# Memory queries of a decoder layer: 68 stationary columns at once, or 64 and 4 apart on halves and quarters of the TensorE array

## The chip, the cores and the metric

The kernel runs on all 8 cores of one Trainium2 chip. Each core computes 64 of the 512 output tokens, with no exchange between cores. The metric is the device time in microseconds of the slowest core.

## What is computed

One layer of a decoder with three blocks, each followed by a layer norm of `ALPHA * x + block(x)`. The change lies between the first norm and the second block, the cross-attention into 256 memory tokens:

```python
mix = jnp.concatenate([fox_out, diff_out, dil_out], axis=2).reshape(B, S, MIX_W) @ w_o[l]
x = layer_norm(ALPHA * x + mix, ln1_g[l], ln1_b[l])
x = layer_norm(ALPHA * x + memory_cross_attention(x, mem, w_mq[l], w_mkv[l], w_mo[l]), ln2_g[l], ln2_b[l])

def memory_cross_attention(x, mem, w_q, w_kv, w_o):
    q = (x @ w_q).reshape(B, S, MEM_HEADS, MEM_HEAD_DIM)
    ...
```

`w_q` is 1024 x 1024 in float32. The product `x @ w_q` gives the memory queries.

## The kernel before, in words

**Tokens.** A core needs 66 tokens up to the third block: its own 64 and two before them, the halo of a causal convolution of width 3 (`OWN` = 64, `HALO` = 2, `NQ` = 66). Two more columns carry the gain and the bias of the first norm (`NX` = 68).

**The weights as a stream.** All weight matrices come from HBM as units of 512 KB (128 x 1024 floats), 130 or so in a fixed order, issued by SyncE into 13 ring slots and a few more (`extra`, later `prob_rows` and `forget_rows`). A slot is loaded again when its unit is released. Most units are split by ScalarE (`w_hi`, line 1142) and VectorE (`w_lo`, line 1459) into two parts of a faster number format; the units of `mq` (the memory queries' weights, 8 units `n` of 128 rows each) and of `down` are used as they are, in plain float32. Each matmul of plain float32 is two instructions on TensorE, each with a weight load of its own: the trace counts 32 instructions for 16 matmuls.

**The order of the work.** Every engine has a list written out by hand, with semaphores between them. Around the change TensorE does this:

1. `turn_sums` (line 874) turns the un-normed sums to columns, 4 tiles of 128 features at a time. VectorE (`gain_pair`, line 1700) multiplies them by the norm's gain on the way from PSUM to `x1`, a pair of tiles at a time, and counts in `ln_out[0]`. `x1` is a part of `tab_rows`.
2. `project_native(n, h)` (line 867) multiplies `x1[:, n, :]`, 128 features by 68 columns, as the stationary operand with one half of unit `n` (512 columns) as the moving one, for `h = 0` and all `n`, then for `h = 1` and all `n`. The norm itself is not applied yet. The unit is released (`direct_used`) in the second round.
3. Meanwhile VectorE finds mean and variance (`moments`, line 1678), ScalarE the reciprocal root (`find_rstd`). `make_mix` (line 893) forms a 68 x 66 matrix `mix` from them on TensorE; VectorE keeps it (`keep_mix`, line 1689). It is the norm as a matrix: multiplied with 68 rows of queries it scales, subtracts the mean's share and adds the bias's share.
4. ScalarE copies a half of the queries from PSUM to `mq_rows`, a part of `bias_rows` (`copy_queries`, line 1298); TensorE multiplies it by `mix` (`turn_mixed`, line 881), which turns and norms at once, 4 matmuls for a half; ScalarE copies the result, scaled, to `act_t` in `act_flat` (`keep_queries`, line 1302). The first half goes this way amid the products of the second.
5. `x1` itself is turned back to rows, 8 transposes (line 915), which VectorE copies to `x1_rows` (line 1730).
6. `carry_back` (line 939) begins the memory attention: it waits for `mq_evac` 1, and at its fourth matmul for `mq_evac` 2.

The third block's `down` (line 1096) already puts its products in two column halves of the array: 64 stationary columns, with `h = 0` writing PSUM partitions 0 to 63 and `h = 1` partitions 64 to 127.

Of the kernel before, what the change touches and what calls it, by code (L numbers as in the profile page):

```python
# [24 lines left out]
ALU = mybir.AluOpType  # L25
ACT = mybir.ActivationFunctionType
# [49 lines left out]
N_COLS = COL_ONES + NQ  # L76
# [206 lines left out]
def build_layer(nc, stream, x_window, x_query, mem_rows, mem_cols, params, tables, last_norm, gate_sums, out):  # L283
# [8 lines left out]
    with ctx:  # L292
# [26 lines left out]
        act_t = act_flat[:, 0:KT * NQ].rearrange("p (k q) -> p k q", k=KT)  # L319
        sq = sb("sq", [P, DIFF // 2, NQ])  # L320
# [71 lines left out]
        mq_rows = bias_rows[0:NX, 0:D]  # L392
# [99 lines left out]
        mq_half_done = sem("mq_half_done")  # L492
# [151 lines left out]
        def _(pe):  # L644
# [218 lines left out]
            def project_native(n, h):  # L863
# [13 lines left out]
            def turn_mixed(rows, bank):  # L877

                pe.wait_ge(mix_ready, 1)
# [3 lines left out]
                return mm  # L883
# [5 lines left out]
            def make_mix():  # L889
# [3 lines left out]
                pe.matmul(ps[0:NX, MIX_BANK, 0:NQ], lift[:, :], rstd_diag[:, :], start=True, stop=True)\  # L893
# [9 lines left out]
            for h in range(2):  # L903
                for n in range(KT):
                    if h == 0:
                        pe.wait_ge(ln_out[0], n // 2 + 1)
                    project_native(n, h)
                    if h == 1 and n == 2:
                        make_mix()
                    if h == 1 and n == 4:  # L910
                        pe.wait_ge(mq_copied, 1)
                        turn_mixed(mq_rows[:, 0:512], MQ_T_BANKS[0]).then_inc(mq_turned, 1)
# [4 lines left out]
            pe.wait_ge(mq_copied, 2)  # L917
            turn_mixed(mq_rows[:, 512:D], MQ_T_BANKS[1]).then_inc(mq_turned, 1)
# [113 lines left out]
            pe.wait_ge(mix_ready, 2)  # L1032
# [96 lines left out]
        def _(act):  # L1129
# [163 lines left out]
            def copy_queries(h):  # L1293
                if h == 0:
                    act.wait_ge(mq_half_done, KT)
# [698 lines left out]
```

## Time and profile before

| what | value |
|---|---|
| median of 3 runs | 323.58 us (323.58 to 341.94) |
| the profiled execution, device time | 323.64 us |
| its span, first to last instruction, slowest core (core 3) | 321.7 us |
| around the span | 1.9 us |
| spans of the 8 cores | 319.5 to 321.7 us |
| granted TensorE clock, by core | 0.987 to 0.996 |
| TensorE matmul busy | 307.5 us, 96% |
| VectorE, ScalarE busy | 205.8 us, 171.7 us |
| bytes moved | 74.91 MB |

The profile is one execution on the core that took longest. A busy TensorE counts a matmul from its start to its modelled end; matmuls overlap, so their pitch (from one start to the next) is read from starts, and the share of the path from the chain of waits.

### The profile page before, as it was taken

How to read it: one execution, taken by the hardware profiler on the slowest of the kernel's cores; microseconds unless marked ns; L12 is line 12 of the kernel's file. 1: busy time of each engine (PE TensorE's matmuls, PEld its weight loads, DVE VectorE, ACT ScalarE, POOL GpSimd, SP SyncE). 2: the span in 40 equal slices, each digit the busy share in tenths (PEclk: the TensorE clock that was granted, in tenths of full speed). 3: DMA queues.
4: the chain of work that ended last, by engine and by line, in shares of the span. 5: the costliest groups of instructions: out<-in, count | busy, mean ns of one | idle time of the engine just before them, and what ended most of it. 6: DMA issues, size and time to landing. Idle time of an engine off the chain costs nothing.

```text
span 321.7 us, 4770 instructions; the slowest of 8 cores (319.5 to 321.7 us)
## 1 busy us (share of the span) xinstructions
PE 307.5 (96%) x1725; PEld 211.1 (66%) x1725; DVE 205.8 (64%) x422; ACT 171.7 (53%) x311; POOL 24.0 (7%) x21
## 2 busy tenths in 40 slices
PE   6799999999999999998999999999899999999991
PEld 5587787766767777666359999876565555555530
DVE  2661153695969658796213446799699999778243
ACT  3553222485455455561115557564599977767240
POOL 0038920500000000000000000000000000000000
PEclk9599999999999999999999999999999999999998
DMA  6899975289200031358999990799999999999801
GB/s 170 310 297 357 317 283 181 96 252 313 91 0 0 2 130 68 130 202 255 293 333 331 344 323 15 235 312 339 354 313 353 309 320 335 352 336 323 302 3 33
DMA packets 21158, 74.91 MB, mean 233 GB/s; under 512 B 2373, under 2 KB 2501, under 8 KB 20813
## 3 DMA queue, kind: packets, MB, share of 16 engines
q1 hardware_dynamic: 20538, 71.30, 67.0%
q10 hardware_dynamic: 597, 3.30, 3.5%
q8 instruction: 14, 0.23, 0.3%
q14 instruction: 9, 0.07, 0.1%
HBM read 74.32 MB, written 0.27 MB: 232 GB/s over the span
## 4 chain that ended last, share of the span: by engine, by line
PE 88%; DVE 5%; DMA 3%; issue 2%; ACT 1%; SPq 1%; DVEq 0%; ACTq 0%
PE ps L1067 19%; PE ps L675 13%; PE ps L693 11%; PE ps L736 10%; PE ps L1096 6%; PE ps L939 4%; PE ps L867 4%; PE ps L999 3%; DMA x_raw<-x_window 3%; PE ps L774 2%; PE ps L983 2%; PE ps L950 2%; PE ps L789 2%; PE ps L814 2%; PE ps L650 1%
## 5 line engine op out<-in xcount | busy, mean ns | idle before, releaser
L1142 ACT ACTIVATE w_hi<-ring 128x1024 fp32r<-128x1024 f32 x51 | 53.5, 1061 | 34.1 <-PE ps L675 10.9
L1459 DVE TENSOR_TENSOR w_lo<-ring,w_hi 128x1024 fp32r<-128x1024 f32 x45 | 55.1, 1243 | 10.8 <-ACT w_hi L1142 10.4
L675 PE MATMUL ps<-x_hi,w_hi 128*128 128x512 f32 x64 | 27.2, 426 | 3.7 <-DVE x_lo L1477 3.6
L675 PE MATMUL ps<-x_hi,w_lo 128*128 128x512 f32 x64 | 26.1, 407 | 0.0
L675 PE MATMUL ps<-x_lo,w_hi 128*128 128x512 f32 x64 | 26.0, 406 | 0.0
L693 PE MATMUL ps<-w_hi,x_hi 128*128 128x512 f32 x64 | 25.9, 405 | 0.0
L693 PE MATMUL ps<-w_hi,x_lo 128*128 128x512 f32 x64 | 25.0, 391 | 0.0
L693 PE MATMUL ps<-w_lo,x_hi 128*128 128x512 f32 x64 | 25.0, 391 | 0.0
L1219 ACT ACTIVATE prob_rows<-prob_rows,neg_max 66x512 f32<-66x512 f32 x20 | 14.3, 717 | 13.7 <-DVE neg_max L1581 13.7
L1510 DVE TENSOR_TENSOR k_lo<-ps,k_hi 128x512 fp32r<-128x512 f32 x8 | 5.5, 692 | 23.4 <-ACT k_hi L1148 23.4
L1392 ACT ACTIVATE bias_rows<-ps,cols 128x64 f32<-128x64 f32 x44 | 15.0, 402 | 9.1 <-PE ps L1076 9.0
L675 PEld LDWEIGHTS ps<-x_hi,w_hi 128*128 128x128 f32 x64 | 12.7, 198 | 10.0 <-issue 3.5
L1067 PE MATMUL ps<-w_hi,in_hi 128*66 128x512 f32 x44 | 17.8, 404 | 0.4 <-ACT in_hi L1287 0.4
L1581 DVE CUSTOM_DVE_ANT_0 prob_rows<-ps,bias_rows 66x512 f32<-66x512 f32 x20 | 13.0, 684 | 7.5 <-issue 7.2
L1067 PE MATMUL ps<-w_hi,in_lo 128*66 128x512 f32 x44 | 17.3, 393 | 0.0
L1067 PE MATMUL ps<-w_lo,in_hi 128*66 128x512 f32 x44 | 17.3, 393 | 0.0
L614 POOL TENSOR_TENSOR w_lo<-ring,w_hi 128x1024 fp32r<-128x1024 f32 x6 | 14.3, 2400 | 18.4 <-ACT w_hi L1142 18.4
L693 PEld LDWEIGHTS ps<-w_hi,x_hi 128*128 128x128 f32 x64 | 12.0, 188 | 4.9 <-issue 2.5
L1459 DVE TENSOR_TENSOR w_lo_more<-ring,w_hi_more 128x1024 fp32r<-128x1024 f32 x11 | 13.4, 1220 | 2.3 <-ACT w_hi_more L1142 2.3
L1812 DVE SCALAR_TENSOR_TENSOR bias_rows<-ps,cols,bias_rows 128x64 f32<-128x64 f32 x44 | 10.4, 279 | 7.1 <-ACT bias_rows L1392 7.1
L867 PE MATMUL ps<-ring,tab_rows 128*68 128x512 f32 x32 | 14.2, 594 | 0.5 <-DVE tab_rows L1700 0.5
L1459 DVE TENSOR_TENSOR w_lo_last<-ring,w_hi_last 128x1024 fp32r<-128x1024 f32 x11 | 13.3, 1220 | 2.1 <-ACT w_hi_last L1142 2.1
(246 smaller groups left out, 664.5 us busy)
## 6 DMA issues: line engine op xcount, KB each, us to landing
ring<-stream SPq DMA_DIRECT2D x97, 512.0 KB, 11.9
extra<-stream SPq DMA_DIRECT2D x19, 512.0 KB, 13.6
prob_rows<-stream SPq DMA_DIRECT2D x6, 512.0 KB, 14.5
forget_rows<-stream SPq DMA_DIRECT2D x6, 512.0 KB, 14.7
x_raw<-x_window SPq DMA_DIRECT2D x8, 256.0 KB, 8.1
ring<-stream SPq DMA_DIRECT2D x4, 256.0 KB, 7.6
mem_t<-mem_cols ACTq DMA_DIRECT2D x1, 1024.0 KB, 12.2
mem_tok<-mem_rows ACTq DMA_DIRECT2D x1, 1024.0 KB, 16.2
```

The costliest lines, as they stand in the source:

```text
L614: pool.tensor_tensor(part(False, n), slot(u), part(True, n).bitcast(F32), ALU.subtract).then_inc(part_lo_pool, 1)
L675: mm = pe.matmul(ps[:, bank, :], w[:, rows], x[:, k, :], start=(k == 0 and t == 0), stop=(k == KT - 1 and t == 2))
L693: mm = pe.matmul(ps[:, tok, :], x[:, 2 * q + k, ts], w[:, cs], start=(q == 0 and k == 0 and t == 0), stop=(q == 3 and k == 1 and t == 2))
L736: mm = pe.matmul(ps[0:width, banks[h], :], x[:, n, 0:width], w[:, cs], start=(n == 0 and t == 0 and fresh), stop=(n == KT - 1 and t == 2))
L867: mm = pe.matmul(ps[0:NX, MQ_BANKS[h], :], x1[:, n, :], slot(u)[:, 512 * h:512 * (h + 1)], start=(n == 0), stop=(n == KT - 1))
L1067: mm = pe.matmul(ps[0:NQ, UP_BANKS[i % 2], :], x[:, k, 0:NQ], w[:, cs], start=(k == 0 and t == 0), stop=(k == KT - 1 and t == 2))
L1096: mm = pe.matmul(ps[OWN * h:OWN * (h + 1), DOWN_BANK, :], gated[:, i, :], slot(u)[:, 512 * h:512 * (h + 1)], start=False, stop=(i == FT - ...
L1142: act.activation(part(True, n), slot(u), ACT.Copy).then_inc(part_hi, 1)
L1219: act.activation(row, row, ACT.Exp, bias=neg_max[:, m:m + 1], scale=-1.0, accum_out=den[:, m:m + 1]).then_inc(exp_done, 1)
L1392: ins = act.activation(conv[:, i % 2, j, :], ps[:, UP_T_BANKS[g][i % 2], j % 2 * NQ + HALO:(j % 2 + 1) * NQ], ACT.Identity, bias=col(COL_C ...
L1459: vec.tensor_tensor(part(False, n), slot(u), part(True, n).bitcast(F32), ALU.subtract)\
L1581: vec.tensor_tensor_reduce(prob[:, m % 4, :], ps[0:NQ, S_BANK[m], :], bias[:, s % 4, :], -1.0, BIG, ALU.add, ALU.min, neg_max[:, m:m + 1]) ...
```

## The change

The 68 columns are taken apart. `own_queries_of(n)` multiplies the own 64 tokens, both halves of a unit one after the other: `h = 0` writes PSUM partitions 0 to 63, `h = 1` partitions 64 to 127 of one bank. `edge_queries_of(n)` multiplies the other four columns (two halo tokens, gain, bias; a new tile `edges`), as four products of 256 columns, each with a quarter of the array: PSUM partitions 0, 32, 64 and 96 of a second bank. The units are taken in pairs, own and then edges, and each is released with its edges. `make_mix` moves behind the edges of the third pair and makes three products: the matrix for the own tokens twice over (128 x 66), one for the edges, and the old 68 x 66 one, which the residual still needs. ScalarE copies the own queries in one piece (128 x 512) and two of the quarters, VectorE the other two. `turn_queries_back`, behind the transposes of `x1`, norms and turns all of them: 8 matmuls for the own tokens over 64 rows each, then 8 for the edges over 4 rows each, added in PSUM. The bank of each half is then copied to `act_t` as before.

```diff
+            def own_queries_of(n):
                 u = UNIT_AT["mq", n]
                 pe.wait_ge(slot_loaded[SLOT[u]], 16 * LOADS[u])
-                mm = pe.matmul(ps[0:NX, MQ_BANKS[h], :], x1[:, n, :], slot(u)[:, 512 * h:512 * (h + 1)], start=(n == 0),
-                               stop=(n == KT - 1))
-                mm.then_inc(mq_half_done if h == 0 else direct_used, 1)
+                for h in range(2):
+                    mm = pe.matmul(ps[OWN * h:OWN * (h + 1), MQ_BANKS[0], :], x1[:, n, HALO:NQ],
+                                   slot(u)[:, 512 * h:512 * (h + 1)], start=(n == 0), stop=(n == KT - 1),
+                                   skip_group_check=True)
+                if n == KT - 1:
+                    mm.then_inc(own_queries_done, 1)
+
+            def edge_queries_of(n):
+                u = UNIT_AT["mq", n]
+                for c in range(QUARTERS):
+                    r, width = ROWS_OF_QUARTER * c, D // QUARTERS
+                    mm = pe.matmul(ps[r:r + 4, MQ_BANKS[1], 0:width], edges[:, n, :], slot(u)[:, width * c:width * (c + 1)],
+                                   start=(n == 0), stop=(n == KT - 1), skip_group_check=True, tile_position=(0, r))
+                mm.then_inc(direct_used, 1)
...
+            def turn_queries_back():
+                pe.wait_ge(mq_copied, 1)
+                pe.wait_ge(mix_ready, 3)
                 for j in range(4):
-                    mm = pe.matmul(ps[:, bank, j * NQ:(j + 1) * NQ], rows[:, j * P:(j + 1) * P], mix[:, :],
-                                   start=True, stop=True)
+                    for h in range(2):
+                        rows = slice(OWN * h, OWN * (h + 1))
+                        pe.matmul(ps[:, MQ_T_BANKS[h], j * NQ:(j + 1) * NQ], own_queries[rows, j * P:(j + 1) * P],
+                                  own_mix[rows, :], start=(j == 0), stop=False, skip_group_check=True)
+                pe.wait_ge(edges_ready, 1 + QUARTERS)
+                for j in range(4):
+                    for h in range(2):
+                        r = OWN * h
+                        mm = pe.matmul(ps[:, MQ_T_BANKS[h], j * NQ:(j + 1) * NQ],
+                                       edge_queries[r:r + 4, j * P:(j + 1) * P], edge_mix[r:r + 4, :],
+                                       start=False, stop=(j == 3), skip_group_check=True, tile_position=(r, 0))
+                        if j == 3:
+                            mm.then_inc(mq_turned, 1)
...
-                pe.matmul(ps[0:NX, MIX_BANK, 0:NQ], lift[:, :], rstd_diag[:, :], start=True, stop=True)\
+                pe.matmul(ps[:, MIX_BANK, 0:NQ], own_lift, rstd_diag[:, :], start=True, stop=True)
+                pe.matmul(ps[:, MIX_BANK, NQ:2 * NQ], edge_lift, rstd_diag[:, :], start=True, stop=True)
+                pe.matmul(ps[0:NX, MIX_BANK, 2 * NQ:3 * NQ], lift[:, :], rstd_diag[:, :], start=True, stop=True)\
                     .then_inc(ln_mixed, 1)
...
-            for h in range(2):
-                for n in range(KT):
-                    if h == 0:
-                        pe.wait_ge(ln_out[0], n // 2 + 1)
-                    project_native(n, h)
...
+            for c in range(KT // 2):
+                pe.wait_ge(ln_out[0], c + 1)
+                own_queries_of(2 * c)
+                own_queries_of(2 * c + 1)
+                pe.wait_ge(edges_ready, 1)
+                edge_queries_of(2 * c)
+                edge_queries_of(2 * c + 1)
+                if c == 2:
+                    make_mix()
...
-            pe.wait_ge(mq_copied, 2)
-            turn_mixed(mq_rows[:, 512:D], MQ_T_BANKS[1]).then_inc(mq_turned, 1)
+            turn_queries_back()
...
+            act.wait_ge(own_queries_done, 1)
+            act.activation(own_queries, ps[:, MQ_BANKS[0], :], ACT.Copy).then_inc(mq_copied, 1)
+            act.wait_ge(direct_used, direct_through("mq", KT - 1))
+            for c in (2, 3):
+                r, width = ROWS_OF_QUARTER * c, D // QUARTERS
+                act.activation(edge_queries[OWN:OWN + 4, c % 2 * width:(c % 2 + 1) * width],
+                               ps[r:r + 4, MQ_BANKS[1], 0:width], ACT.Copy).then_inc(edges_ready, 1)
+            keep_queries(0)
+            keep_queries(1)
...
             for c in range(KT // 2):
                 gain_pair(0, c)
+            vec.wait_ge(ln_out[0], KT // 2)
+            vec.tensor_copy(edges[:, :, 0:HALO], x1[:, :, 0:HALO]).then_inc(edges_ready, 1)
             vec.wait_ge(ln_rows[0], 2)
             moments(0)
             lift_mean()
```

VectorE further gets, in `lift_mean`, seven small instructions that lay out the two wider matrices for `make_mix`, in `keep_mix` three copies in place of one, and behind them, once the last unit is released, the copies of two quarters.

TensorE's list at the third and the fourth pair of units. Before, at the end of the second half's products; `ring` is the unit, `tab_rows` holds `x1`, `lift` and `rstd_diag` make `mix`, and `bias_rows` holds the copied queries:

```order
L893 MATMUL ps<-rstd_diag,lift 68x66 [waits ln_lifted,ln_scale]
L867 MATMUL ps<-ring,tab_rows 68x512 [waits slot_loaded8]
L867 MATMUL ps<-ring,tab_rows 68x512 [waits slot_loaded12]
L881 MATMUL ps<-mix,bias_rows 128x66 [waits mix_ready,mq_copied]
L881 MATMUL ps<-mix,bias_rows 128x66 x3
L867 MATMUL ps<-ring,tab_rows 68x512 [waits slot_loaded0]
L867 MATMUL ps<-ring,tab_rows 68x512 [waits slot_loaded9]
L867 MATMUL ps<-ring,tab_rows 68x512 [waits slot_loaded1]
L915 MATMUL ps<-ident,tab_rows 68x128 x8
L881 MATMUL ps<-mix,bias_rows 128x66 [waits mix_ready,mq_copied]
L881 MATMUL ps<-mix,bias_rows 128x66 x3
L939 MATMUL ps<-act_flat,ring 128x128 [waits mq_evac,slot_loaded10,spares_zeroed]
```

Now, from the edges of the third pair on; line 882 is the own tokens, 896 the edges, 935 to 937 `make_mix` (`prob_t` holds the wide matrices):

```order
L896 MATMUL ps<-ring,edges 4x256 [waits edges_ready]
L896 MATMUL ps<-ring,edges 4x256 x7
L935 MATMUL ps<-rstd_diag,prob_t 128x66 [waits ln_lifted,ln_scale]
L936 MATMUL ps<-rstd_diag,prob_t 128x66
L937 MATMUL ps<-rstd_diag,lift 68x66
L882 MATMUL ps<-ring,tab_rows 64x512 [waits slot_loaded9,ln_out0]
L882 MATMUL ps<-ring,tab_rows 64x512
L882 MATMUL ps<-ring,tab_rows 64x512 [waits slot_loaded1]
L882 MATMUL ps<-ring,tab_rows 64x512
L896 MATMUL ps<-ring,edges 4x256 [waits edges_ready]
L896 MATMUL ps<-ring,edges 4x256 x7
```

Then, between the transposes of `x1` (line 958) and `carry_back` (line 981); `sq` holds the two matrices of the norm:

```order
L958 MATMUL ps<-ident,tab_rows 68x128 x8
L915 MATMUL ps<-sq,bias_rows 128x66 [waits mix_ready,mq_copied]
L915 MATMUL ps<-sq,bias_rows 128x66 x7
L921 MATMUL ps<-sq,bias_rows 128x66 [waits edges_ready]
L921 MATMUL ps<-sq,bias_rows 128x66 x7
L981 MATMUL ps<-act_flat,ring 128x128 [waits mq_evac,slot_loaded10,spares_zeroed]
```

The four matmuls that turned the first half amid the products are gone from there: all sixteen of line 915 and line 921 now stand directly ahead of `carry_back`, which waits for ScalarE's copy of their result.

## Rows read from the trace of the kernel before

**Rows 1.** The page: busy time of TensorE, and its chain of waits by engine
```profile
PE 307.5 (96%) x1725; PEld 211.1 (66%) x1725; DVE 205.8 (64%) x422; ACT 171.7 (53%) x311; POOL 24.0 (7%) x21
...
PE 88%; DVE 5%; DMA 3%; issue 2%; ACT 1%; SPq 1%; DVEq 0%; ACTq 0%
```

**Rows 2.** Busy time by stretch: span, PE, PEld, DVE, ACT, POOL, clock, DMA
```profile
152.30:168.80 16.50, 16.49 (x58) 7.21 (x59) 3.56 (x13) 2.42 (x6) 0.00 (x0) 1.00 0.99 310
168.80:191.00 22.20, 22.20 (x200) 22.09 (x200) 9.03 (x13) 11.73 (x28) 0.00 (x0) 1.00 1.00 339
191.00:215.00 24.00, 24.00 (x191) 21.93 (x191) 18.34 (x34) 16.64 (x33) 0.00 (x0) 1.00 0.57 187
```

**Rows 3.** Chain of waits in time, at the queries: start us, us, what
```profile
152.31 9.63 PE ps L867 x22
161.94 0.12 PE ps L893 x2
162.06 1.72 PE ps L867 x4
163.78 0.84 PE ps L881 x8
164.62 2.58 PE ps L867 x6
167.20 0.87 PE ps L915 x8
168.08 0.92 PE ps L881 x8
```

**Rows 4.** Timeline of TensorE: the first turned half, and the first carry_back
```profile
163.62 1.00 PE L881 MATMUL ps<-mix,bias_rows 68*128 68x66 f32 x8
...
168.83 2.03 PE L939 MATMUL ps<-act_flat,ring 128*128 128x128 f32 x16
```

**Rows 5.** Timeline around 311.25 us: down's instructions, two units in turn
```profile
310.80 0.60 PE L1096 MATMUL ps<-extra,mem_q_flat 128*64 128x512 f32 x2
...
311.23 0.60 PE L1096 MATMUL ps<-forget_rows,mem_q_flat 128*64 128x512 f32 x2
```

**Rows 6.** Chain of waits in the third block: down between full-width products
```profile
301.33 2.92 PE ps L1067 x12
...
304.50 2.77 PE ps L1067 x12
307.27 1.87 PE ps L1096 x8
...
309.53 5.33 PE ps L1096 x24
```

**Rows 7.** Timeline of TensorE: scores on two row halves of the array
```profile
139.79 0.39 PE L774 MATMUL ps<-k_lo,q_hi 64*66 64x512 f32 x2
140.01 0.40 PE L774 MATMUL ps<-k_hi,q_lo 64*66 64x512 f32 x2
```

**Rows 8.** Timeline of ScalarE: copies of the queries, with idle time and releaser
```profile
155.24 0.35 ACT L1282 ACTIVATE rstd_diag<-ident,den 66x66 f32<-66x66 f32 x1
...
164.66 0.39 ACT L1302 ACTIVATE act_flat<-ps 128x264 f32<-128x264 f32 x1 [4.67 <-PE ps L881]
167.24 0.59 ACT L1298 ACTIVATE bias_rows<-ps 68x512 f32<-68x512 f32 x1 [2.19 <-PE ps L867]
```

**Rows 9.** Timeline of VectorE: a small copy, the gains, and a wide PSUM copy
```profile
146.96 0.17 DVE L1627 COPY tab_rows<-cols 128x16 f32<-128x16 f32 x1
...
151.57 1.64 DVE L1700 TENSOR_SCALAR tab_rows<-ps,cols 128x66 f32<-128x66 f32 x8 [0.68 <-PE ps L874]
...
181.35 0.43 DVE L1734 COPY forget_rows<-ps 128x264 f32<-128x264 f32 x1
```

**Rows 10.** Chain of waits: from ScalarE's copy back to TensorE
```profile
227.83 0.32 ACT in_hi L1287
...
228.20 5.76 PE ps L1067 x24
```

More of the change, by code:

```diff
@@ L75 @@
 COL_ONES = COL_LAM + 4 * (HD // 2)
-N_COLS = COL_ONES + NQ
+COL_HALF_ONES = COL_ONES + NQ
+N_COLS = COL_HALF_ONES + 1
+QUARTERS = 4
+ROWS_OF_QUARTER = 32
 GROUPS = FT // 2
@@ L319, in build_layer @@
         act_t = act_flat[:, 0:KT * NQ].rearrange("p (k q) -> p k q", k=KT)
+        edges = sb("edges", [P, KT, 4])
         sq = sb("sq", [P, DIFF // 2, NQ])
@@ L391, in build_layer @@
         y_rows = bias_rows[0:NQ, 0:D]
-        mq_rows = bias_rows[0:NX, 0:D]
+        own_queries = bias_rows[:, 0:D // 2]
+        edge_queries = bias_rows[:, D // 2:D]
+        spread = prob_t[:, :, :, :].rearrange("p a t q -> p (a t q)")
+        own_lift, edge_lift = spread[0:NQ, 0:P], spread[0:NQ, P:2 * P]
+        minus_ones = spread[0:NQ, 2 * P:2 * P + 2]
+        own_mix, edge_mix = sq[:, 0, :], sq[:, 1, :]
         x1_rows = bias_rows[0:NX, D:2 * D]
@@ L491, in build_layer @@
         weighted_lo_done = sem("weighted_lo_done")
-        mq_half_done = sem("mq_half_done")
+        edges_ready = sem("edges_ready")
+        own_queries_done = sem("own_queries_done")
         mq_copied = sem("mq_copied")
@@ L1030, in add_first_norm @@
                           stop=False)
-            pe.wait_ge(mix_ready, 2)
+            pe.wait_ge(mix_ready, 4)
             add_first_norm(0)
@@ L1304, in keep_queries @@
                                scale=X_SCALE).then_inc(mq_evac, 1)
-            for h in range(2):
-                copy_queries(h)
-                keep_queries(h)
+            act.wait_ge(own_queries_done, 1)
[7 more added lines that the diff above has]
+            keep_queries(1)
             def keep_carried(g, j):
@@ L1626, in put_gains @@
                 both = col(COL_LN[0][0], 2 * KT).rearrange("p (a k) -> p k a", a=2)
+                vec.tensor_copy(edges[:, :, HALO:], both)
                 vec.tensor_copy(x1[:, :, NQ:], both).then_inc(gains_in, 1)
@@ L1682, in lift_mean @@
             def lift_mean():
+                vec.memset(minus_ones, -1.0)
+                chain(vec.memset(edge_lift, 0.0))
+                vec.tensor_copy(own_lift[:, 0:OWN], ident[0:NQ, HALO:NQ])
+                vec.tensor_copy(own_lift[:, OWN:2 * OWN], ident[0:NQ, HALO:NQ])
+                for h in range(2):
+                    chain(vec.tensor_copy(edge_lift[:, OWN * h:OWN * h + HALO], ident[0:NQ, 0:HALO]))
                 vec.wait_ge(ln_var[0], 1)
+                means = edge_lift.rearrange("p (c e) -> p c e", c=2)[:, :, HALO:HALO + 1]
+                chain(vec.tensor_scalar(means, minus_ones.unsqueeze(2), mean_var[:, 0:1], None, ALU.mult))
                 vec.tensor_scalar(lift[:, NQ:NQ + 1], mean_var[:, 0:1], -1.0, None, ALU.mult).then_inc(ln_lifted, 1)
```

28 lines of the change are left out of this document (11 added, 17 removed).

## The prediction

> **What bounds the kernel now.** I read the page first. TensorE is busy for 96% of the span, and 88% of the chain that ended last is TensorE's own work [rows 1]. A change is therefore worth what it does to TensorE's row of work, if that row is also full around the edit. So next I took the busy time by stretch: from 152.3 to 168.8 us, where the queries are made, TensorE is busy for 16.49 of 16.50 us at full clock (1.00), and the 46 us behind it are as full [rows 2]. In the chain of waits this stretch is TensorE alone: 13.93 us of products (line 867), 0.12 of `make_mix`, 1.76 of `turn_mixed` and 0.87 of transposes [rows 3]. VectorE and ScalarE work there for 3.6 and 2.4 us [rows 2], and their waits end on TensorE [rows 8, 9]. So what counts is when the first `carry_back` starts, at 168.83 us in this execution [rows 4], 16.52 us after the first product [rows 3]. DMA is at 0.99 in the stretch, but falls to 0.57 in 191 to 215 us [rows 2]: it is ahead of TensorE there, not behind it.
>
> **The change part by part.**
>
> *Own tokens.* The third block's `down` has the very shape of the new product, two halves of the array with 512 columns each. In a pass of 16 instructions more, line 1096 takes 5.33 - 1.87 = 3.46 us, so 0.216 each [rows 6], half of what line 867 takes: 9.63 / 22 = 0.44 [rows 3]. The 32 instructions cost 32 x 0.216 = 6.92 us.
>
> *Edges.* 8 units of four products are 64 instructions with 256 columns, half as long as those of `down`: 0.43 / 2 = 0.216 us for a slot. The trace shows two instructions of different columns sharing a slot, never four. Bounds: four share one, 16 slots or 3.46 us; each alone, 64 or 13.8 us. Less than 3.46 has no ground, since four groups are all there are. Rows 5 decide which end is nearer. A matmul of plain float32 is two instructions on the same columns, and the code gives both of one half before the other half's. Yet two of the unit in `extra` start together at 310.80, and the next two that start, at 311.23, are both of the next unit [rows 5]. Had the instructions started strictly in the code's order, with the second waiting for the first of its own half, each unit's last would share its slot with the next unit's first. So one group's waiting second instruction doesn't hold up another group, and I take four to a slot, 3.46 us.
>
> *Changes of the array's shape.* Between full-width work, 8 instructions of `down` take 1.87 us where 8 x 0.216 = 1.73 are theirs, and the products behind them take 2.92 instead of 2.77 [rows 6]. Each change costs about 0.15 us. No row shows one from halves to quarters; bounds 0 and 0.3, and I take 0.15. Own, edges, own, edges, own, edges, `make_mix`, own, edges: 8 changes behind the first, 1.20 us.
>
> *make_mix.* The old product is 0.12 us [rows 3]. The two wide ones load 128 columns of weights, as line 881 does at 1.76 / 16 = 0.11 an instruction [rows 3]: 4 x 0.11 + 0.12 = 0.56 us.
>
> The last product's slot thus ends at 152.31 + 6.92 + 3.46 + 1.20 + 0.56 = 164.45 us.
>
> *Transposes of x1.* As before, 0.87 and one change of shape: 165.47.
>
> *Turning.* 16 instructions for the own tokens, over 64 rows each, then 16 for the edges over 4. The scores show two row halves starting together: two at 139.79, two at 140.01 [rows 7]. So 8 slots of 0.11 each time, plus a change: 1.03 each, 166.50 and 167.53. Alone they would take 1.76 each, the upper bound; the lower one is none below 0.88, as a 128-column load costs that in rows 3 for any number of rows I see.
>
> *The new wait.* Until now the first half was turned and copied amid the products, so `mq_evac` 1 was there long before `carry_back`, and only its fourth matmul waited for the second. Now both copies stand behind the last turning matmul. The first turned batch ended 0.16 us after its slot (1.00 against 0.84), ScalarE began 0.04 later and took 0.39 [rows 3, 4, 8], and TensorE follows ScalarE by 0.05 [rows 10]. TensorE stands still for 0.64 us, until 168.17; all that follows is behind it, and ScalarE's second copy ends before the fourth matmul wants it or within 0.1 us of it. So 168.17 takes the place of 168.83: a gain of 0.66 us.
>
> *What is hidden.* The copy of the edges' halo columns comes behind the gains, 151.57 + 1.64, and costs about 0.17 like the other small copy [rows 9]; it is there at 153.4, and the first pair's own tokens run until 154.0. Without that cover it would cost what is missing. The moments behind it are 0.17 later, and so is ScalarE's `rstd_diag`: 155.24 + 0.35 + 0.17 = 155.8 [rows 8]. VectorE's seven small instructions, again 0.17 each, end 1.2 us behind the moments, by 156.6 at the latest, and `make_mix` is not reached before 161.0. The three copies of its result, at most 0.43 each [rows 9], end by 163.1, wanted at 165.5. ScalarE's copy of the own queries, 0.59 [rows 8], runs beside the last edges and ends at 164.3. Two copies of a quarter on each engine, at most 0.43 each [rows 9], end at 165.5; the edges' turning begins at 166.5. The units are released pair by pair, the first two some 2.9 us into the products instead of in their second half, so SyncE's queue issues eight loads earlier. With DMA at 0.99 [rows 2] they land hardly earlier, and they stand in their queue behind what was issued before.
>
> *Sum.* Own products, edges, changes and `make_mix` take 12.14 us where 14.05 stood; the transposes 1.02 for 0.87; turning 2.06 for 1.76; the wait 0.64 for none. That is 15.86 for 16.68, of which the chain counts 0.16 behind the start of `carry_back`; start to start, 15.86 for 16.52. The profiled execution took 323.64 us, 1.9 of it around the span, and the median is 323.58: the same within 0.1. **323.64 - 0.66 = 323.0 us.** Within 2% is what a measurement of this kernel can tell from no change, and this is a tenth of it.
>
> **The rivals.**
>
> *Only two of the four quarters run at a time*, the case that ends slower. If the two instructions of one product block what stands behind them, each quarter's first instruction shares a slot only with the second of the quarter before: 32 slots, 6.92 us instead of 3.46. Time: 323.0 + 3.46 = 326.4 us. For it: no row has four groups, and the list gives both instructions of a quarter before the next. Against it: rows 5. It decides from the fourth extra slot of 0.216 on, since the gain is 0.66. The Trainium skill (TensorE: Matmul & The Clock Gate, Part 3) says that matmuls start and end strictly in program order and that only weight loads are pulled ahead; by that rule this rival would hold. In this trace `down` speaks against it. The same part gives 2.38 times for three column tiles, which spread over four would make the edges an estimated 4.4 us and the end 323.9.
>
> *Each quarter alone.* 64 slots, 10.4 us more: 333.4 us. For it: nothing but that the trace has no four-wide row. Against it: `down` shares two to a slot.
>
> *The turning over rows doesn't overlap.* 0.88 more for each of two: 324.8 us. For it: the scores are one instruction a product, the turning two, and both load 128 columns. Against it: rows 7.
>
> *The changes of shape cost nothing between halves and quarters, and little elsewhere.* Eleven are in the sum, 1.65 us: 321.3 us. For it: an own product and an edge product both leave the rows whole. Against it: 0.15 in both directions around `down` [rows 6].
>
> *The gain doesn't reach the end*, 323.6 us: the stages behind might wait for transfers that don't come earlier, or the early loads push back the memory tokens. For it: DMA 0.99 to 1.00 from 152 to 191 us. Against it: 0.57 behind that, with TensorE at 24.00 of 24.00 [rows 2].
>
> **How the numbers follow.** Forecast 0.57; two at a time 0.16; turning apart 0.09; cheap changes 0.07; doesn't reach the end 0.06; each alone 0.04; something slower than all of these 0.01. The range goes from the cheap changes, 321.3, to two at a time, 326.5, and leaves each quarter alone out; the forecast by itself would be 322.3 to 323.7. Faster by over 2% would mean 6.5 us out of a stretch of 16.5 and has no case: 0.01. Slower by over 2% is each quarter alone and what lies beyond: 0.05. Within 2%: 0.94.
>
> **What would show it.** In the profile after: own products at 0.43 us for a pair; eight edge instructions, those of a unit, in 0.43 us, four starting within some tens of ns (right), or in 0.86 (two at a time) or 1.7 (alone); the last product's slot ending near 164.5; the two turnings at about 1.0 us each; one wait of TensorE for ScalarE ahead of `carry_back`, about 0.6 us, and none for `edges`; `carry_back` at about 168.2. A wait of TensorE for VectorE's matrices or for the memory tokens would make the prediction wrong in its cover, and a clock below 1.00 in the stretch in a way that no row prepares for.

## The result: 1.063 times the time before, and the profile after

The median of four executions is 344.05 us (343.21 to 366.44), against 323.58 before: a ratio of 1.063, 95% interval 1.060 to 1.065. The forecast was 323.0, its range 321.3 to 326.5. The profiled execution took 344.49 us with a span of 342.3. In what follows an execution is said to have a drop when a pair of neighbouring cores (0 and 1, 2 and 3, 4 and 5, 6 and 7) shows a mean granted clock near 0.90 or lower. All four executions have one, on all four pairs; in the 366.44 one die stood at 0.81 to 0.83.

The page comes first again. TensorE's busy time and the granted clock by slices of 8.6 us:

```profile
PE 328.1 (96%) x1809; PEld 224.6 (66%) x1809; DVE 208.0 (61%) x435; ACT 172.0 (50%) x312; POOL 22.9 (7%) x21
...
PEclk9899999999999999999898888888888888888886
```

TensorE is busy for 20.6 us more than in [rows 1], at the same 96%, and from the 22nd slice on, 180 us after the start, the clock reads 8 up to the last slice but one. A kernel with more work in one stretch would show it in that stretch; here half the span has become slower. So I read the local stretch and the clock apart. First the timeline of TensorE on core 6, the slowest (start, length, line, operation, idle time ahead and what ended it), which answers to [rows 2 to 4]:

```profile
151.56 1.94 PE L882 MATMUL ps<-ring,tab_rows 128*64 128x512 f32 x8 [0.53 <-DVE tab_rows L1761]
153.42 1.05 PE L896 MATMUL ps<-ring,edges 128*4 128x256 f32 x16
154.40 1.94 PE L882 MATMUL ps<-ring,tab_rows 128*64 128x512 f32 x8
...
160.09 0.44 PE L935 MATMUL ps<-rstd_diag,prob_t 66*128 66x66 f32 x2
160.36 0.39 PE L936 MATMUL ps<-rstd_diag,prob_t 66*128 66x66 f32 x2
160.59 0.29 PE L937 MATMUL ps<-rstd_diag,lift 66*68 66x66 f32 x2
160.80 1.94 PE L882 MATMUL ps<-ring,tab_rows 128*64 128x512 f32 x8
162.67 1.05 PE L896 MATMUL ps<-ring,edges 128*4 128x256 f32 x16
163.65 1.07 PE L958 MATMUL ps<-ident,tab_rows 128*68 128x128 f32 x8
164.64 1.11 PE L915 MATMUL ps<-sq,bias_rows 64*128 64x66 f32 x16
165.68 1.11 PE L921 MATMUL ps<-sq,bias_rows 4*128 4x66 f32 x16
167.36 3.58 PE L981 MATMUL ps<-act_flat,ring 128*128 128x128 f32 x16 [0.56 <-ACT act_flat L1337]
...
175.33 1.05 PE L981 MATMUL ps<-act_flat,ring 128*128 128x128 f32 x8
...
178.13 1.11 PE L981 MATMUL ps<-act_flat,ring 128*128 128x128 f32 x7
```

The queries behave as forecast. From the first product to `carry_back` (line 981) it is 167.36 - 151.56 = 15.80 us, where 15.86 was worked out and 16.52 stood before. A pair of units takes 1.86 for its own tokens and 0.98 for its 16 edge instructions. The only new wait is the 0.56 us for ScalarE. But the first 16 instructions of `carry_back` take 3.58 us, and [rows 4] had 2.03; later 8 of them take 1.05, and from 178 on 7 take longer than 8 did. The busy time by stretch of the same core, and then of core 3 in the same execution, says why (the column behind the engines is the granted clock):

```profile
core 6: us, PE busy (x) PEld busy (x) DVE busy (x) ACT busy (x) POOL busy (x), PEclk, DMA share, GB/s
164.00:167.30 3.30, 2.79 (x39) 2.39 (x37) 2.00 (x5) 1.01 (x4) 0.00 (x0) 1.00 1.02 367
167.30:170.90 3.60, 3.54 (x17) 3.58 (x18) 0.00 (x0) 0.47 (x2) 0.00 (x0) 0.53 0.99 337
170.90:177.40 6.50, 6.50 (x60) 6.50 (x59) 2.45 (x2) 4.00 (x8) 0.00 (x0) 1.00 1.00 326
177.40:215.00 37.60, 37.60 (x276) 36.10 (x276) 19.26 (x40) 19.76 (x47) 0.00 (x0) 0.81 0.61 210
215.00:335.00 120.00, 119.39 (x520) 64.91 (x518) 84.18 (x167) 74.19 (x124) 0.00 (x0) 0.81 0.77 256
...
core 3: us, PE busy (x) PEld busy (x) DVE busy (x) ACT busy (x) POOL busy (x), PEclk, DMA share, GB/s
160.00:168.00 8.00, 7.44 (x78) 4.96 (x78) 2.77 (x8) 2.15 (x6) 0.00 (x0) 1.00 1.00 333
168.00:172.00 4.00, 4.00 (x38) 4.00 (x37) 1.23 (x1) 2.21 (x6) 0.00 (x0) 1.00 1.03 356
180.00:190.00 10.00, 10.00 (x78) 9.97 (x77) 3.13 (x7) 4.47 (x12) 0.00 (x0) 0.81 1.00 334
```

Two things happen to TensorE's clock on core 6. Behind the turning and the wait it stands near 0.5, its lower level of 1.2 GHz, for some 3.4 us; this costs 3.58 - 2.03 = 1.6 us there. Then it is back at 1.00 (2.4 GHz) for 6.5 us of full work, and at 177.4 us it goes to 0.81, between the two levels, for 161 us. All eight cores did this, between 175.6 and 177.4 us of their own time, but only five (0, 1, 2, 4 and 6) had been at 0.5 before: cores 3, 5 and 7 took 2.02 us for those 16 instructions and went from 1.00 straight to 0.81, each beside a core of its pair that had been at 0.5. The second is the 20 us.

### The profile page after: what moved, and what is told of

Same layout as the page of the kernel before. It is cut to its first block, busy times and chain, and to the rows that moved or that the text cites. A ratio compares the mean times of both kernels' runs of the same rounds, so it can differ in the third digit from the quotient of the medians.

```text
span 342.3 us, 4948 instructions; the slowest of 8 cores (339.8 to 342.3 us)
## 1 busy us (share of the span) xinstructions
PE 328.1 (96%) x1809; PEld 224.6 (66%) x1809; DVE 208.0 (61%) x435; ACT 172.0 (50%) x312; POOL 22.9 (7%) x21
## 4 chain that ended last, share of the span: by engine, by line
PE 85%; DMA 5%; DVE 3%; SPq 2%; issue 2%; POOL 1%; ACT 1%; DVEq 0%; ACTq 0%
PE ps L1109 21%; PE ps L704 11%; PE ps L747 10%; PE ps L686 8%; PE ps L1138 7%; PE ps L981 5%; DMA tab_rows<-tables 5%; PE ps L1041 4%; PE ps L1025 3%; PE ps L992 2%; PE ps L785 2%; PE ps L882 2%; PE ps L825 1%; PE ps L800 1%; SPq L590 1%
## 5 line engine op out<-in xcount | busy, mean ns | idle before, releaser
L1500 DVE TENSOR_TENSOR w_lo<-ring,w_hi 128x1024 fp32r<-128x1024 f32 x45 | 54.2, 1219 | 13.8 <-ACT w_hi L1184 13.4
L1109 PE MATMUL ps<-w_hi,in_hi 128*66 128x512 f32 x44 | 19.5, 443 | 0.4 <-ACT in_hi L1329 0.4
L1109 PE MATMUL ps<-w_lo,in_hi 128*66 128x512 f32 x44 | 19.1, 433 | 0.0
L1109 PE MATMUL ps<-w_hi,in_lo 128*66 128x512 f32 x44 | 19.0, 433 | 0.0
L686 PEld LDWEIGHTS ps<-x_hi,w_lo 128*128 128x128 f32 x64 | 12.6, 196 | 2.9
```

Of the source, the lines that this page charges most:

```text
L686: mm = pe.matmul(ps[:, bank, :], w[:, rows], x[:, k, :], start=(k == 0 and t == 0), stop=(k == KT - 1 and t == 2))
L1109: mm = pe.matmul(ps[0:NQ, UP_BANKS[i % 2], :], x[:, k, 0:NQ], w[:, cs], start=(k == 0 and t == 0), stop=(k == KT - 1 and t == 2))
L1500: vec.tensor_tensor(part(False, n), slot(u), part(True, n).bitcast(F32), ALU.subtract)\
```

## The experiments

The question is what took the clock, and whether the change does it always. Times are of the slowest core. The counts of all experiments in one table ("no drop" is the median of the executions without one; the second chip is that of e1 to e4, the third that of e5 to e15, the fourth that of e16 and e17; on which the first measurement ran isn't known, and of its executions before only the times are on record, so 341.94 is counted as a drop by its time):

| kernel | executions with a drop | no drop, us |
|---|---|---|
| before: first measurement, second, third, fourth chip | 1 of 4, 0 of 1, 7 of 49, 1 of 17 | 323.6, 323.2, 323.6, 323.7 |
| changed: first measurement | 4 of 4 | none |
| changed, third chip: e5, e9, e15 | 0 of 10, 3 of 10, 2 of 9 | 323.7, 324.3, 324.2 |
| changed, fourth chip: e16 | 4 of 6 | 325.0 |
| without most edges: e1 | 2 of 3 | 319.7 |
| filled behind the turning: e2, e6 | 0 of 1, 2 of 10 | 324.2, 324.3 |
| turning first, filled: e14, e17 | 1 of 10, 0 of 12 | 322.8, 323.6 |
| edges last: e7 | 3 of 3 | none |
| turning first: e10 | 6 of 6 | none |
| before with a pause: e3 | 0 of 1 | 328.5 |
| before with thin products: e8 | 1 of 3 | 328.1 |
| before with a dense piece ahead: e4, e12, e11 | 0 of 1, 3 of 3, 6 of 7 | 330.7, none, 343.6 |
| before with a dense piece amid: e13 | 1 of 3 | 331.2 |

**e1: without the quarters.** The edges are left out for seven of eight units, so that the own products of the first six units form one piece.

```diff
-                edge_queries_of(2 * c)
-                edge_queries_of(2 * c + 1)
+                if c == 3:
+                    edge_queries_of(2 * c + 1)
```

> The changed kernel without the quarter products of seven of the eight units (those of the last unit stand alone, so seven eighths of the edges' sums are left out; the units are released with the own tokens' products). Theory lull (the thin work ahead of carry_back, that is few-row turning, transposes and the wait for ScalarE, lets TensorE's activity sink, and its return on all cores brings the granted clock down to 0.81 for the rest): turning and wait are all still there, so the clock falls to 0.81 again, near 172 us, and the run takes about 340 us. Theory density (own tokens fill 128 columns of the array where 68 were, and this stretch brings the clock down some us later): 0.81 again, about 340 us. Theory quarters (four products at once are what brings it down): the clock stays at 1.00 and the run takes 323.0 less 7/8 of 3.46 and six changes of shape of 0.15, 319 us.

338.93 and 339.64 us with a drop of one pair, 319.69 without. Seven eighths of the quarters are not needed for a drop. Without one the time is 3.5 us below the 323.21 of the kernel before on that chip; the 56 missing edge instructions, four to a slot of 0.216, and six changes of shape come to 3.9.

**e2 and e6: the wait filled** with 16 full-width instructions on the identity.

```diff
             turn_queries_back()
+            warm_up(8)
```

> The changed kernel with 8 full-width 128x128x128 products of the identity (16 instructions of 0.11 us, 1.76 us) behind the turning, in place of the idle wait for ScalarE; they cost 1.76 less the 0.64 of the wait. Theory lull: no core shows a stretch at 0.5 ahead of carry_back, and if that lull is what counts the clock stays at 1.00: about 324 us. Theories density and quarters: nothing that they rest on is changed, so 0.81 from about 178 us on and 344 to 345 us.

> The changed kernel with 8 full-width products in place of the wait ahead of carry_back, once more and timed. If the fill keeps the clock up: 324.2 us in all or nearly all executions, clock 0.986 to 0.996. If the one look was luck: 0.81 in most of them, about 345 us.

e2: 324.17 us. e6: a median of 324.6, ratio 1.0025, interval 0.999 to 1.006, and 2 of 10 executions with a drop (344.98 and 359.11). In neither profile does any core stand at 0.5 on the way into `carry_back`. So the stretch at the lower level went away where TensorE was kept at work, but what is saved is spent on the filling, and drops don't disappear.

**e3: a pause in the kernel before**, by 16 copies on ScalarE that `carry_back` waits for.

```diff
+            for f in range(2 * KT):
+                ins = act.activation(weighted[:, f * 2 * NQ:(f + 1) * 2 * NQ], ps[:, MQ_T_BANKS[1], 0:2 * NQ], ACT.Copy)
+            ins.then_inc(lull_over, 1)
```

> The kernel before, with TensorE made to wait in front of carry_back for 16 more copies on ScalarE (some 4 us in which TensorE does nothing); no product is changed. Theory lull: the clock falls as in the changed kernel, 323.6 + 4 + some 19 = 346 us, with 0.81 from some us after the wait. Theories density and quarters: neither is there, so the clock is 1.00 behind the wait, perhaps with a few us at 0.5, and the run takes 327 to 330 us.

328.45 us. The timeline of core 3:

```profile
166.68 1.08 PE L882 MATMUL ps<-mix,bias_rows 68*128 68x66 f32 x8
171.06 3.62 PE L941 MATMUL ps<-act_flat,ring 128*128 128x128 f32 x16 [3.30 <-issue]
```

All eight cores went to 0.5 for 3.4 us and `carry_back` took 3.62 us as in the changed kernel, and no core went to 0.81 afterwards. The pause is all that was added, and the lower level came with it; no drop followed the lower level in this one execution.

**e4 and e12: 32 own-token instructions ahead of the kernel before**, which nothing reads; e11 has them three times over.

```diff
+            for n in range(KT):
+                pe.wait_ge(ln_out[0], n // 2 + 1)
+                u = UNIT_AT["mq", n]
+                pe.wait_ge(slot_loaded[SLOT[u]], 16 * LOADS[u])
+                for h in range(2):
+                    pe.matmul(ps[OWN * h:OWN * (h + 1), 6, :], x1[:, n, HALO:NQ], slot(u)[:, 512 * h:512 * (h + 1)],
+                              start=(n == 0), stop=(n == KT - 1), skip_group_check=True)
```

> The kernel before, with the own tokens' products in halves added ahead of its own 16 (16 matmuls, 32 instructions of 0.216 us, 6.9 us, into a bank that nobody reads); nothing thin is added. Theory density: the clock falls to 0.81 some 10 to 25 us behind them and the run takes about 323.6 + 7 + 19 = 350 us. Theories lull and quarters: 1.00 throughout and 330.5 us.

> The kernel before with 16 of the own tokens' products in halves in one piece of 6.9 us ahead of its own, as looked at once at 330.7 us. Theory density: a pair of cores at 0.81 in most executions, about 350 us. Without it: 330.7 us and 0.81 no oftener than in the kernel before.

> The kernel before with three times 16 of the own tokens' products in halves ahead of its own products, 20.7 us of them in one piece, into a bank that nobody reads. Theory density (a long piece of products that fill all 128 columns brings a pair of cores to 0.81, as with the edges last): 0.81 within these 20 us on most pairs in most executions, 360 to 370 us. Without it: 323.7 + 20.7 = 344.4 us at a clock of 0.98 to 0.99.

e4 took 330.72 us with no drop, on the second chip. On the third the same kernel (e12) took 351.56 with a drop in 3 of 3, a ratio of 1.085, interval 1.077 to 1.093; e11 took 365.96 with a drop in 6 of 7 and 343.63 in the seventh. Stretches of one execution of e12, core 3 of a fallen pair and core 0 of one that held:

```profile
core 3: us, PE busy (x) PEld busy (x) DVE busy (x) ACT busy (x) POOL busy (x), PEclk, DMA share, GB/s
145.00:155.00 10.00, 9.15 (x70) 5.54 (x69) 6.19 (x19) 1.52 (x5) 0.00 (x0) 1.00 0.83 272
157.00:160.00 3.00, 3.00 (x10) 0.78 (x7) 0.00 (x0) 0.00 (x0) 0.00 (x0) 0.81 0.97 302
...
317.00:340.00 23.00, 23.00 (x108) 10.83 (x108) 11.17 (x39) 11.22 (x27) 0.00 (x0) 1.00 0.12 40
...
core 0: us, PE busy (x) PEld busy (x) DVE busy (x) ACT busy (x) POOL busy (x), PEclk, DMA share, GB/s
157.00:160.00 3.00, 3.00 (x9) 1.04 (x8) 0.00 (x0) 0.00 (x0) 0.00 (x0) 1.00 0.96 307
```

The piece begins at 151.4 us and the clock of core 3 falls at 156.0, inside it, without quarters, turning or `carry_back`. Ahead of the piece stand what stands ahead of the products in the kernel before too: eight small transposes (line 874, 66 columns) and a wait of 0.53 us for VectorE. The level ends 160 us later although TensorE then works 23.00 of 23.00 us at 1.00. So the drop is not the clock of a busy TensorE: it is set off at a point and lasts some 160 us.

**e5, e9 and e15: the changed kernel again**, unaltered, on the third chip.

> The changed kernel as it is, to see how often the clock falls. If the change itself brings it down: 0.81 behind carry_back in all or nearly all executions, 343 to 345 us. If the first four executions only met a bad moment of that chip: most executions at a clock of 0.98 to 0.99 and the time that the sum gives, 323.0 us.

> The changed kernel once more. If the stretch at 0.81 hangs on the chip and the moment as much as on the kernel, some executions here are at 323 to 324.5 us and some at 343 to 345 us, with pairs of cores at a mean clock of 0.90; if the ten undisturbed executions of the second measurement are the rule, all are at 323.7 us; if the first four are, all at 344 us.

> The changed kernel a fourth time, beside the others on whatever chip this is: if chips differ, 344 us and all pairs at 0.90 on one like that of the first measurement, mostly 323.1 to 324.6 us on one like that of the second and third.

323.73 us, ratio 0.9995 (0.998 to 1.001); 324.42, ratio 0.9999 (0.997 to 1.003); 324.22, ratio 1.0003 (0.997 to 1.004), each ratio without the executions that had a drop. 5 of 29 had one, 7 of 49 of the kernel before on that chip. This was the turn of the study: the 20 us are a matter of how often. Without a drop the two kernels can't be told apart by these times, as each interval also holds the forecast's 0.998. In the profile of e5, four cores passed through the lower level (1, 3, 5 and 7) and four did not:

```profile
core 0: 318.4 us, clock 0.994
core 1: 321.0 us, clock 0.983
core 2: 319.4 us, clock 0.992
core 3: 321.9 us, clock 0.988
```

In the busy time by stretch, core 3 and then core 2 at the start of `carry_back`:

```profile
168.00:171.00 3.00, 3.00 (x17) 3.00 (x17) 0.00 (x0) 0.28 (x1) 0.00 (x0) 0.55 1.00 336
...
168.00:171.00 3.00, 3.00 (x29) 3.00 (x28) 1.23 (x1) 1.50 (x3) 0.00 (x0) 1.00 1.01 314
```

At 0.55 core 3 gets through 17 instructions where core 2 does 29. Cores 1 and 3 end 2.6 us later than 0 and 2 on average, more than the 1.6 of `carry_back`; 1.0 of it is there at their first own products already. Here are those of core 3 and core 2, with their `carry_back`:

```profile
151.62 1.94 PE L882 MATMUL ps<-ring,tab_rows 128*64 128x512 f32 x8 [0.53 <-DVE tab_rows L1761]
167.42 3.59 PE L981 MATMUL ps<-act_flat,ring 128*128 128x128 f32 x16 [0.56 <-ACT act_flat L1337]
...
150.58 1.94 PE L882 MATMUL ps<-ring,tab_rows 128*64 128x512 f32 x8 [0.53 <-DVE tab_rows L1761]
166.38 2.02 PE L981 MATMUL ps<-act_flat,ring 128*128 128x128 f32 x16 [0.56 <-ACT act_flat L1337]
```

Counted from each core's first product of the queries to its end, the cores fall into clean groups, which the time of the slowest core hides. The eight cores of the kernel before take 169.4 to 169.6 us. In the profiles of e5, e9, e15 and e16, the 17 cores of the changed kernel whose clock stayed at 1.00 take 168.6 to 169.0, and of the 15 that passed through the lower level 14 take 170.2 to 170.6 and one 171.7. So the 0.7 us gained in the stretch reach the end where the clock stays up, and the lower level turns them into a loss of about 0.9.

**e7: the edges last**, so that the own products stand together, 24 instructions ahead of `make_mix` and 8 behind it.

```diff
-                pe.wait_ge(edges_ready, 1)
-                edge_queries_of(2 * c)
-                edge_queries_of(2 * c + 1)
                 if c == 2:
                     make_mix()
+            pe.wait_ge(edges_ready, 1)
+            for n in range(KT):
+                edge_queries_of(n)
```

> The changed kernel with the quarter products of all eight units behind the own tokens' products of all eight, so that dense and thin work don't alternate; thin work then lies together ahead of carry_back, 3.46 + 0.9 + 2 us and the wait, and five changes of shape (0.75 us) are gone. Theory thin lull (carry_back's start behind a longer thin stretch brings the clock down): 0.81 in all or nearly all, about 343 us. Theory alternation (the swing between dense halves and thin quarters, four times, is what brings it down): 1.00 behind carry_back, about 322.3 us and at most 1.7 us more for a stretch at 0.5.

343.15 us, a drop in 3 of 3, of one or two pairs. The timeline of core 5, a fallen one:

```profile
150.55 5.65 PE L882 MATMUL ps<-ring,tab_rows 128*64 128x512 f32 x24 [0.53 <-DVE tab_rows L1761]
...
159.23 4.38 PE L896 MATMUL ps<-ring,edges 128*4 128x256 f32 x64
163.54 1.24 PE L958 MATMUL ps<-ident,tab_rows 128*68 128x128 f32 x8
```

Here the clock fell at 154.5 us, inside line 882, before the edges, the turning and the wait. The edges by themselves take 163.54 - 159.23 = 4.31 us at a clock of 0.81. On core 2, which held 1.00, it is 3.57, with the change of shape behind them: four to a slot, as forecast (3.46 and 0.15).

**e8: 64 thin products in the kernel before**, quarters of four columns with the identity, ahead of `carry_back`.

```diff
+            for n in range(2 * KT):
+                for c in range(4):
+                    pe.matmul(ps[32 * c:32 * c + 4, 6, 0:P], x1[:, n % KT, OWN:NX], ident[:, :], start=(n == 0),
+                              stop=(n == 2 * KT - 1), skip_group_check=True, tile_position=(0, 32 * c))
```

> The kernel before with 64 thin products (4 columns, on quarters of the array, 128 columns of the identity, 3.5 us) ahead of carry_back; nothing else changed. Theory thin lull: the clock falls to 0.81 some us behind carry_back's start, 323.4 + 3.5 + about 19 = 346 us. Theory alternation: 1.00, and 327 to 328.7 us with perhaps a stretch at 0.5.

328.95 and 327.25 us, and 346.21 with a drop of cores 0 and 1; ratio of the two 1.013 (1.008 to 1.019). No core stood at 0.5 there in the profile. One drop in three can't be told from the 1 in 7 of the kernel before.

**e10: the turning ahead of the transposes of `x1`**, which cover the wait.

```diff
+            turn_queries_back()
             for k in range(KT):
...
             mm.then_inc(x1_turned, 1)
-            turn_queries_back()
```

> The changed kernel with the transposes of x1 between the turning and carry_back: the copies of the quarters, done 1.06 us behind the last product, are covered by the first turning (1.03), and the transposes (1.02) cover ScalarE's copy of the result (0.64), so TensorE stands still nowhere. By the sum 0.6 us less than the changed kernel, and if the stretch at 0.5 ahead of carry_back hangs on the idle wait, another 1.7 us less on the cores that had it: 321.5 to 323.1 us. If the thin turning alone brings that stretch, 322.5 to 323.1. On the 0.81 theory density says nothing new here, since the products are unchanged.

341.95 us, a drop in 6 of 6, of one to three pairs. Core 7 of the fallen pair and core 0 beside it, in one execution:

```profile
core 7: us, PE busy (x) PEld busy (x) DVE busy (x) ACT busy (x) POOL busy (x), PEclk, DMA share, GB/s
165.00:169.00 4.00, 4.00 (x39) 4.00 (x38) 1.28 (x2) 2.10 (x5) 0.00 (x0) 1.00 1.00 346
170.00:215.00 45.00, 45.00 (x331) 43.50 (x330) 23.02 (x44) 23.59 (x52) 0.00 (x0) 0.81 0.70 236
215.00:329.00 114.00, 113.39 (x489) 61.76 (x489) 81.45 (x164) 71.77 (x122) 0.00 (x0) 0.81 0.80 266
330.00:335.00 5.00, 2.83 (x16) 0.77 (x12) 1.84 (x8) 0.40 (x3) 0.00 (x0) 1.00 0.00 0
...
core 0: us, PE busy (x) PEld busy (x) DVE busy (x) ACT busy (x) POOL busy (x), PEclk, DMA share, GB/s
165.00:169.00 4.00, 4.00 (x42) 3.93 (x39) 1.28 (x2) 1.78 (x5) 0.00 (x0) 1.00 1.00 343
170.00:215.00 45.00, 45.00 (x369) 41.86 (x368) 28.38 (x49) 27.95 (x58) 0.00 (x0) 1.00 0.81 268
215.00:329.00 114.00, 96.25 (x471) 50.97 (x468) 79.33 (x169) 68.56 (x119) 0.00 (x0) 0.97 0.77 256
```

The same program does 369 instructions in 45 us on the one and 331 on the other; the spans are 318.9 and 339.5 us, so one drop costs 20.6. The wait is gone and with it the 0.5: the clock is 1.00 up to 169, and no lower level comes before the drop. The six cores that held ended at 317.3 to 318.9 us, below the 319.5 to 321.7 of the kernel before; from the first own product to the end they took 167.8 to 168.2, 1.5 us less than the 169.4 to 169.6 of the kernel before. The order that does best on cores that hold is thus one in which a pair always fell.

**e13: the dense piece of e12 between the two rounds** of the kernel's own products, with `h == 1` and no waits.

```diff
             for h in range(2):
+                if h == 1:
+                    for n in range(KT):
...
```

> The kernel before with the same 6.9 us of the own tokens' products in halves as in the run of the dense piece, into the same unread bank, but between the two rounds of its own products instead of ahead of them, so that the dense piece follows 7 us of products with 68 columns and not the short turning matmuls. Theory density (a dense piece of some us suffices): pairs at 0.81 in most executions, 351 us, from 3 to 5 us behind its start. Theory step (what counts is the rise from thin work to a dense piece): 0.81 no oftener than in the kernel before, 330.7 us.

331.76 and 330.67 us, ratio 1.020 (1.012 to 1.029), and 349.72 with a drop. The piece took 7.0 us at a clock of 1.00 in the profile, which is of an execution without a drop, with the same instructions as in e12. So the piece doesn't always do it, and what ran before it may matter. With 1 of 3 against 3 of 3 this is a lean, not a proof.

**e14 and e17: e10 with eight instructions on the identity** ahead of `carry_back`, and **e16: the changed kernel beside e17**, on the fourth chip.

```diff
             mm.then_inc(x1_turned, 1)
+            warm_up(4)
```

> The changed kernel with the transposes last and, between them and carry_back, 4 full-width products of the identity (8 instructions, 0.88 us). Theory step: the fill lies between thin and dense work as in the fill run, so 0.81 is rarer than the six in six of the transposes last; undisturbed it takes 321 + 0.9 = 322 us. Theory density: carry_back itself is as dense as with the transposes last, so 0.81 as often, 342 us.

> The changed kernel unaltered, once more, beside e17. Theory (whether the clock of a pair of cores goes to 0.81 behind the rise from the thin turning into carry_back is a matter of chance that differs from chip to chip or from hour to hour): on a chip that drops readily, most executions at 342 to 345 us with pairs at a mean clock near 0.90 and an onset at 175 to 178 us, as in the first measurement; on one that doesn't, 323.1 to 324.7 us with 5 in 29 disturbed, as in the three calls before. Rival (the first measurement was an accident of its moment, and the change is neutral everywhere): 323.1 to 324.7 us with no more disturbed executions than before has in the same call.

> The changed kernel with its turning ahead of the transposes and eight identity products (0.88 us) ahead of carry_back, as in e14. Theory (filling the wait with dense work keeps TensorE at 1.00 into carry_back and saves the 1.7 us of the clock's half level): 322.6 to 322.9 us undisturbed on most executions, about 1.3 us below e16 beside it, with a ratio to the kernel before of 0.996 to 0.998; disturbed no more often than e16. Rival (the 0.998 of e14 was noise): the same time as e16 within 0.5 us, ratio 1.000.

e14: 323.33 us, ratio 0.998 (0.995 to 1.001), a drop in 1 of 10; the changed kernel beside it (e15) had 2 in 9. e16: 342.71 us at the median; 342.97, 356.74, 342.71 and 342.71 with a drop, 326.8 and 323.21 without. e17 beside it: 323.56, ratio 0.999 (0.996 to 1.002), no drop in 12; the kernel before, 1 in 17. Had the four drops of e16 and e17 been spread over their 18 executions by chance, all would fall on e16's six in 15 of 3060 cases. For e16 and the kernel before, five drops in 23 executions, four or more would fall on e16 in 261 of 33649. Stretches of core 7 in e17:

```profile
164.00:168.00 4.00, 4.00 (x48) 3.85 (x47) 1.65 (x4) 0.85 (x3) 0.00 (x0) 1.00 1.01 354
168.00:176.00 8.00, 8.00 (x74) 8.00 (x74) 2.68 (x3) 4.67 (x10) 0.00 (x0) 1.00 0.98 331
176.00:215.00 39.00, 39.00 (x320) 36.24 (x319) 25.82 (x46) 24.14 (x52) 0.00 (x0) 1.00 0.75 244
```

All at 1.00, where the first measurement had 0.53, 1.00 and 0.81. The filling is all that e14 has beyond e10. So the first measurement was hardly an accident: here too the changed kernel dropped in most executions and the kernel before seldom, and the order with filling did not drop; on the third chip the two kernels dropped about equally often. That e17 would end 1.3 us below the changed kernel is not borne out by the times: 323.56 against 323.21 and 326.8, too few to tell. From the first own product to the end its eight cores took 168.7 to 169.0 us, as the changed kernel's do at 1.00, and 1.5 us less than those that pass through the lower level.

## Why the prediction was wrong

*Own tokens*, right: 1.86 us a pair of units, with its change of shape, against 8 x 0.216 + 0.15 = 1.88.

*Edges*, right: 0.98 a pair with its change, against 1.01. *Two of four at a time* would have given 1.88, *each alone* 3.6; both fall. By the program-order rule of the Trainium skill (TensorE: Matmul & The Clock Gate, Part 3) the first of these would hold; the trace disagrees, with 16 instructions in 0.98 us, and the measurement decides.

*Changes of shape*, right, 0.12 to 0.13 inside both for 0.15. *make_mix*, right: 0.71 (160.09 to 160.80) with its change, for 0.56 + 0.15. The transposes began 12.09 us after the first product, for 12.14 + 0.15 = 12.29.

*Transposes* with the change behind them 0.99 for 1.02; the own tokens' *turning* 1.04 for 1.03, so the row halves do overlap; the edges' turning and the wait 167.36 - 165.68 = 1.68 for 0.88 + 0.64 = 1.52, so the four rows overlap too. That these small misses nearly cancel, 15.80 for 15.86, is luck. No other wait came up: the covers of the edges' copy and of the matrices held.

*The sum* failed in its last step, "323.64 - 0.66". It carries the local gain to the end on the silent assumption that TensorE's clock behind the stretch is that of the profiled execution, 1.00. Where that held, the gain did reach the end: 168.7 us from the first product for 169.5, so the rival that it doesn't reach the end falls. Two terms were missing. The wait was priced as 0.64 us of standing still, but on 20 of the 40 cores in the five profiles of the changed kernel the clock goes to its lower level on the way into `carry_back`, up to 1.6 us more, and without a drop such a core ends about 0.9 later than before. And the chance of a drop was taken to be what it was before: this is the term that missed by 20 us in the first measurement, with a drop in 4 of 4 executions where the kernel before had 1 of 4. The prediction's last paragraph names "a clock below 1.00 in the stretch in a way that no row prepares for" but gives it no chance and no price, though the times of before pointed to it: their range reached 341.94, 18 us above the median.

What sets a drop off is inferred from counts, not shown. In the profiles it fell inside a piece of own products that stood together (e7, e12, e11) or in `carry_back` behind the turning (the changed kernel, e10). Drops were rarer where TensorE went from long full work into such a piece (e13, 1 of 3), and where identity products stood ahead of `carry_back` (e14, e17; e6 less so). The lower level isn't needed (e10, where no core had it) and came without a drop (e5, e3); a drop came with seven eighths of the quarters gone (e1). I hold to a rise from lighter to full work as the likeliest cause. It stays open against the mere density of the piece, as e13 has three executions; and it doesn't say why the chips differ (e4 against e12, e5 against e16), nor why the filling helps, by its zeros or by its place. That the filling helps is better founded: e14 is e10 with eight identity instructions more, and the drops went from 6 of 6 to 1 of 10 on one chip, while the changed kernel beside them had 3 of 10 and 2 of 9.

## What to carry to other kernels

Where one of a handful of executions lies far above the rest, price that level as a case of its own and ask whether the change makes it more frequent; a sum of busy times holds only at the clock of the rows it was made from. When a stretch turns out as forecast and the end doesn't, read the granted clock by stretch on every core before looking for a wait. A short wait in front of full-width work can cost more than its length, here 1.6 us of clock behind 0.56 us of wait. Covering it with work that is there anyway took that away (e10), and yet that order dropped in 6 of 6: so count executions, and don't go by the spans of the cores that held.

## What was not expected of the hardware

- The granted clock has a stretch at 0.8125 that comes on pairs of neighbouring cores 0.2 to 0.3 us from each other (each by its own core's start), lasts some 160 us (159.5 to 160.5 in e7, e10, e11 and e12) and ends while the kernel still runs: 155.8 to 315.7 us on core 2 of e12, 169.1 to 329.2 on core 6 of e10. The Trainium skill (TensorE: Matmul & The Clock Gate, Part 1, Seeing it yourself) tells of a limiter at 13/16, 1.95 GHz, that takes a whole die once three of its cores run dense products and holds while the load lasts. The level agrees; in e12 the fallen cores 2 and 3 stood beside 0 and 1 at 1.00, and the level ended while TensorE was busy for 23.00 of 23.00 us.
- A drop costs 20.6 us (e10), though 160 us at 0.81 would lose 0.19 x 160 = 30 of work at 1.00. Part of the rest is waiting that the slower clock fills: from 215 to its end at 318.9, core 0 is busy for 96.25 of 103.9 us, and core 7 for 113.39 of 114.
- Four column groups of the array share a slot in plain float32, two instructions a product: 64 instructions in 3.57 us at full clock, with the change of shape behind them (e7, core 2).
